# DeltaNet recurrence: merging the 32-wide block inverses with full 128-wide products, or with the non-zero blocks alone

## The chip, the cores and the metric

The kernel runs on one core of one Trainium2 chip. Times are device microseconds (us) of that core for one execution; lower is better. The time before is the median of three executions, 2446.55 us (2443.35 to 2447.3).

## The reference

One step of a two-layer decoder for 512 prompt tokens and 8 x 4 sample tokens, d_model 1024, all in fp32. Layer 0 has a pooling mixer, layer 1 a gated DeltaNet; each layer has two feed-forward networks around its mixer. The change lies in the DeltaNet's chunked recurrence, whose core is, for each of 16 heads and each chunk:

```python
lower = jnp.where(strict, jnp.einsum('bhnid,bhnjd->bhnij', kb, k) * decay, 0.0)
a_mat = eye + lower
t_mat = lax.linalg.triangular_solve(a_mat, eye, left_side=True, lower=True, unit_diagonal=True)
u = jnp.einsum('bhnij,bhnje->bhnie', t_mat, vb)
w = jnp.einsum('bhnij,bhnjd->bhnid', t_mat, kb * jnp.exp(gc)[..., None])
```

So a unit lower triangular matrix is inverted for each head and chunk. The kernel takes chunks of 128 tokens where the reference takes 64; the result is the same.

## The kernel before

The five engines each run their own stream, joined by semaphores. The DeltaNet part of all streams is written by one planner: `plan` is a list of slots, `put(at, step, g, c)` puts a step into slot `at`. In every slot each engine first does its share of a quarter of a projection unit (`quarter`, on PE 12 matmuls of 272 columns, fp32r, at L1341), then the steps of the slot in the order in which they were put. Heads go in 4 groups `g` of 4 heads (`h`), tokens in 4 chunks `c` of 128; so there are 16 chunks with n = 4g + c, each doing 4 heads at a time. PE executes strictly in program order, so a step that is short on PE brings the next quarter forward.

The inverse of a 128 x 128 matrix is made in two parts. The four 32 x 32 diagonal blocks are inverted on DVE for a whole group (step `solve`), written to DRAM (`x_blocks`, and transposed `u_blocks`, whose other blocks are zero) and read back as X and U, both block diagonal, [128, 4 heads, 128] (L810, L813). Then two merges follow: level 0 (`lv == 0`) makes two 64-wide inverses out of four 32-wide ones, level 1 one 128-wide out of the two. X is the inverse, U its transpose; only U is needed after level 1. `low` holds the transposed strictly lower matrix.

Each level has two steps:

- `level_z`: on PE at L1421, four fp32 matmuls, one per head, 128 x 128 by 128 columns, into PSUM bank E0. On DVE at L2656 the bank is multiplied by a mask (`halves[lv]`, from the constants) that leaves the blocks of this level, into Z.
- `level_ux`: on PE at L1430, four such matmuls of Z and U into bank E1, and at level 0 four more at L1434, of U and Z, into E0. On DVE at L2660 U minus E1 into U, and at level 0, at L2662, X minus E0 into X.

For a chunk whose base slot is b, `level_z` is in slots b and b + 4, `level_ux` in b + 2 and b + 6; the next chunk's base is b + 5. The finished U goes to `new_values` (L1460). The four small steps for the sample tokens (`s_products` at L1490, `s_inverse`, `s_level_z` at L1509, `s_state` at L1523 and others) use fp32 matmuls with narrow weights or few columns; they serve below as measures. Each fp32 matmul of 128 columns stands in the trace as two records, so "x8" at L1421 is four matmuls; a transpose stands as one.

Of the kernel before, what the change touches and what calls it, by code (L numbers as in the profile page):

```python
# [17 lines left out]
P = 128  # L18
# [30 lines left out]
GROUPS = 4  # L49
GROUP_UNITS = 12  # L50
BLOCK = 32
UB = CW - 1 + SEQ + NB * (CW - 1 + NS)
G, GC, KDEC, MBETA, BETA = range(5)

# [113 lines left out]
def build(nc, consts, I, O):  # L168
# [3 lines left out]
    ALU = mybir.AluOpType  # L172
    ctx = ExitStack()
    with ctx:
# [9 lines left out]
        cst = sb("cst", [P, consts.shape[1]])  # L184
# [2 lines left out]
        fix = cst[:, 256:256 + 64].rearrange("p (g t) -> p g t", g=4)  # L187
        ones = cst[:, 320:448]
        upto = cst[:, 448:576]
        halves = [cst[:, 576 + 128 * n:704 + 128 * n] for n in range(2)]  # L190
        upto4 = cst[0:32, 832:864]
        same4 = cst[0:32, 864:896]
        pairs4 = cst[0:32, 896:928]
# [86 lines left out]
        z_r = sem("z_r")  # L280
        up_ps = sem("up_ps")
        up_r = sem("up_r")
# [150 lines left out]
        low = carve(room, 0, CHUNKS, 4, P)  # L433
# [3 lines left out]
        U = [carve(room, 5632 + 512 * i, 4, P) for i in range(2)]  # L437
        X = [carve(room, 6656 + 512 * i, 4, P) for i in range(2)]
# [4 lines left out]
        Z = [carve(room, (11904, 21920)[i], 4, P) for i in range(2)]  # L443
# [586 lines left out]
        def _(pe):  # L1030
# [200 lines left out]
            for t, n in TT:  # L1231
                for kk in range(2):
# [3 lines left out]
                    for k in range(4):  # L1236
                        last = pe.transpose(aux[b % 2][:, k * n:(k + 1) * n], xt[0:n, t, (4 * kk + k) * P:(4 * kk + k + 1) * P],
                                            ident[0:n, 0:n])
# [56 lines left out]
            def delta():  # L1295
                C0, C1, E0, E1, E2, E3 = 0, 1, 2, 3, 4, 5
# [3 lines left out]
                def claim(bank, *emptied):  # L1300
                    for wait in held.get(bank, ()):
                        pe.wait_ge(*wait)
                    held[bank] = (emptied,)
# [51 lines left out]
                bank = [acc[1][:, 0, :], acc[1][:, 1, :]] + [a[:, :] for a in aux]  # L1355

                def part(b, h, rows_of=P, width=P):
                    return bank[b][0:rows_of, h * width:(h + 1) * width]

                for at in range(len(plan)):  # L1360
                    quarter(at)
                    for step, g, c in plan[at]:
                        n = CHUNKS * g + c
# [3 lines left out]
                        if step == "gate_rows":  # L1367
# [3 lines left out]
                            for t, rows_of in TT:  # L1371
                                last = pe.transpose(bank[C0][0:rows_of, t * 2 * HV:(t + 1) * 2 * HV], ba[:, t * P:t * P + rows_of],
                                                    ident[0:2 * HV, 0:2 * HV])
# [10 lines left out]
                        elif step == "tails":  # L1384
                            pe.wait_ge(tail_c, 2 * c + 2)
                            claim(C0, tail_r, c + 1)
                            for i in range(2):
                                last = pe.transpose(part(C0, i, 27), tailc[i], ident)
# [8 lines left out]
                        elif step == "decay_sum":  # L1397
# [3 lines left out]
                            for h in range(4):  # L1401
                                last = pe.transpose(part(C1, h), gates[:, GC, c, 4 * g + h:4 * g + h + 1].broadcast_to([P, P]), ident)
                            last.then_inc(gcb_ps, 1)
                        elif step in ("low_products", "att_products"):
# [4 lines left out]
                            for k in range(2):  # L1409
                                last = pe.matmul(part((C0, C1)[z], k), kv[:, k, 0, tok], kv[:, k, z, tok], start=True, stop=True)  # L1410
                            last.then_inc((low_ps, att_ps)[z], 1)
                        elif step == "level_z":
                            n, lv = CHUNKS * g + c // 2, c % 2
# [4 lines left out]
                                pe.wait_ge(up_r, 2 * n + 1)  # L1418
                            claim(E0, z_r, 2 * n + lv + 1)
                            for h in range(4):  # L1420
                                last = pe.matmul(part(E0, h), low[:, c // 2, h, :], X[n % 2][:, h, :], start=True, stop=True)  # L1421
                            last.then_inc(z_ps, 1)
                        elif step == "level_ux":
                            n, lv = CHUNKS * g + c // 2, c % 2
# [2 lines left out]
                                pe.wait_ge(u_in_r[n % 2], 16 * (n // 2 + 1))  # L1427
                            claim(E1, up_r, 2 * n + lv + 1)
                            for h in range(4):
                                last = pe.matmul(part(E1, h), Z[n % 2][:, h, :], U[n % 2][:, h, :], start=True, stop=True)  # L1430
                            if lv == 0:
                                claim(E0, up_r, 2 * n + 1)
                                for h in range(4):
                                    last = pe.matmul(part(E0, h), U[n % 2][:, h, :], Z[n % 2][:, h, :], start=True, stop=True)  # L1434
                            last.then_inc(up_ps, 1)
                        elif step == "keys_by_token":
                            claim(C0, kdec_r, n + 1)
                            for k in range(2):
                                last = pe.transpose(part(C0, k), kv[:, k, 0, tok], ident)
                            last.then_inc(kt_ps, 1)  # L1440
                        elif step == "right_side":
                            pe.wait_ge(v_in[n % 2], 16 * (n // 2 + 1))
                            claim(E2, rhs_r, n + 1)
                            if c == 0:
                                for h in range(4):
                                    last = pe.transpose(part(E2, h), vt[n % 2][:, h, :], ident)
                            else:
# [4 lines left out]
                                for h in range(4):  # L1452
                                    last = pe.matmul(part(E2, h), vt[n % 2][:, h, :], ident, start=False, stop=(h == 3))
                            last.then_inc(rs_ps, 1)
                        elif step == "new_values":
# [3 lines left out]
                            for h in range(4):  # L1459
                                last = pe.matmul(part(E1, h), U[n % 2][:, h, :], rhs[:, h, :], start=True, stop=True)  # L1460
                            last.then_inc(vn_ps, 1)
                        elif step == "outputs":
# [3 lines left out]
                            for h in range(4):  # L1466
                                last = pe.matmul(part(E2, h), kdec[:, h, :], vn[:, h, :], start=True, stop=True)
# [702 lines left out]
        def _(dve):  # L2170
# [322 lines left out]
            def delta():  # L2493
# [40 lines left out]
                def four(bank, rows_of=P, n=P):  # L2534
                    return bank[0:rows_of, 0:4 * n].rearrange("p (h i) -> p h i", h=4)
# [11 lines left out]
                for at in range(len(plan)):  # L2547
                    quarter(at)
                    split_next(at)
                    for step, g, c in plan[at]:  # L2550
# [98 lines left out]
                        elif step == "level_z":  # L2649
# [3 lines left out]
                                dve.wait_ge(up_ps, 2 * n + 1 if lv else 2 * n - 2)  # L2653
                            if g and c == 2:
                                dve.wait_ge(ds_s, 8 * g)
                            dve.tensor_tensor(Z[n % 2], four(e0), halves[lv].unsqueeze(1).broadcast_to([P, 4, P]), ALU.mult).then_inc(z_r, 1)  # L2656
                        elif step == "level_ux":
                            n, lv = CHUNKS * g + c // 2, c % 2
                            dve.wait_ge(up_ps, 2 * n + lv + 1)
                            last = dve.tensor_tensor(U[n % 2], U[n % 2], four(e1), ALU.subtract)  # L2660
                            if lv == 0:
                                last = dve.tensor_tensor(X[n % 2], X[n % 2], four(e0), ALU.subtract)  # L2662
                            last.then_inc(up_r, 1)
                        elif step == "keys_by_token":
                            dve.wait_ge(kt_ps, n + 1)
# [208 lines left out]
```

## Time and profile before

| | |
|---|---|
| median of 3 executions | 2446.55 us |
| span of the profiled execution | 2438.2 us |
| PE busy | 2323.7 us, 95% |
| DVE busy | 1615.7 us, 66% |
| ACT busy | 1107.1 us, 45% |
| POOL busy | 1081.0 us, 44% |
| mean granted TensorE clock | 0.979 |

The profile gives the profiled execution's own time as its span, 2438.2 us, from the first to the last instruction; the median of the timed executions is 8.35 us above it, which takes in what lies around the span. Matmuls are pipelined, so the ends of PE's records are modelled and overlap; what a group costs is read from start to start. The recurrence with its merges runs from about 1390 us to 1930 us.

### The profile page before, as it was taken

How to read it: one execution, taken by the hardware profiler on the slowest of the kernel's cores; microseconds unless marked ns; L12 is line 12 of the kernel's file. 1: busy time of each engine (PE TensorE's matmuls, PEld its weight loads, DVE VectorE, ACT ScalarE, POOL GpSimd, SP SyncE). 2: the span in 40 equal slices, each digit the busy share in tenths (PEclk: the TensorE clock that was granted, in tenths of full speed). 3: DMA queues.
4: the chain of work that ended last, by engine and by line, in shares of the span. 5: the costliest groups of instructions: out<-in, count | busy, mean ns of one | idle time of the engine just before them, and what ended most of it. 6: DMA issues, size and time to landing. Idle time of an engine off the chain costs nothing. (4 is left out here: it accounts for less than half of the span.)

```text
span 2438.2 us, 45181 instructions
## 1 busy us (share of the span) xinstructions
PE 2323.7 (95%) x17635; PEld 2230.1 (91%) x17635; DVE 1615.7 (66%) x2988; ACT 1107.1 (45%) x2320; POOL 1081.0 (44%) x833
## 2 busy tenths in 40 slices
PE   7999999699999999999988999999999998999998
PEld 6999999599999999999977898888987987999998
DVE  6776584878576588685744757567665347785584
ACT  4443354344343454443446454565554244443343
POOL 2665562066565546655631031130222532665562
PEclk9999999899999999999998999999999999999999
DMA  3232323022333312323222424435345242233322
GB/s 124 79 104 88 104 83 106 21 66 91 122 105 105 104 53 90 119 77 98 92 86 57 130 73 117 129 84 142 90 122 162 87 149 74 79 96 96 105 83 76
DMA packets 294605, 235.58 MB, mean 97 GB/s; under 512 B 37339, under 2 KB 284788, under 8 KB 294107
## 3 DMA queue, kind: packets, MB, share of 16 engines
q1 hardware_dynamic: 294395, 232.71, 31.3%
q8 instruction: 141, 2.31, 0.4%
q14 instruction: 69, 0.57, 0.1%
HBM read 207.20 MB, written 27.93 MB: 96 GB/s over the span
## 5 line engine op out<-in xcount | busy, mean ns | idle before, releaser
L892 POOL TENSOR_TENSOR w_l<-raw,w_h 128x512 fp32r<-128x512 f32 (+1 forms) x424 | 529.1, 1268 | 305.9 <-ACT w_h L1632 305.9
L892 POOL TENSOR_TENSOR w_l<-wsum,w_h 128x512 fp32r<-128x512 f32 x216 | 332.0, 1545 | 365.4 <-ACT w_h L1632 365.4
L1143 PE MATMUL acc<-hid,w_h 128*128 128x272 f32 x2432 | 462.9, 289 | 11.7 <-DVE y L2253 11.7
L1632 ACT ACTIVATE w_h<-raw 128x512 fp32r<-128x512 f32 (+1 forms) x576 | 323.1, 585 | 169.3 <-PE acc L1143 112.5
L1143 PEld LDWEIGHTS acc<-hid,w_h 128*128 128x128 f32 x2432 | 384.8, 189 | 13.2 <-issue 13.2
L1143 PE MATMUL acc<-hid,w_l 128*128 128x272 f32 x1216 | 350.7, 288 | 0.0
L1632 ACT ACTIVATE w_h<-wsum 128x512 fp32r<-128x512 f32 x216 | 134.9, 624 | 260.4 <-DVE wsum L2190 244.5
L2255 DVE TENSOR_TENSOR y<-acc,y 128x272 f32<-128x272 f32 x192 | 84.7, 441 | 253.8 <-PE acc L1143 231.1
L1143 PEld LDWEIGHTS acc<-hid,w_l 128*128 128x128 f32 x1216 | 230.2, 189 | 0.0
L1341 PE MATMUL acc<-hhi,dhi 128*128 128x272 f32 (+1 forms) x1040 | 197.0, 311 | 14.8 <-POOL hlo L1019 4.7
L2174 DVE TENSOR_TENSOR w_l<-raw,w_h 128x512 fp32r<-128x512 f32 x152 | 173.4, 1149 | 34.8 <-ACT w_h L1632 32.9
L1682 ACT ACTIVATE hid<-hidf 128x272 fp32r<-128x272 f32 x176 | 75.2, 427 | 266.6 <-DVE hidf L2380 192.3
L1125 PE MATMUL acc<-hlo,w_h 128*128 128x272 f32 x624 | 180.2, 289 | 0.0
L1125 PE MATMUL acc<-hhi,w_l 128*128 128x272 f32 x624 | 179.7, 288 | 0.0
L1341 PEld LDWEIGHTS acc<-hhi,dhi 128*128 128x128 f32 (+1 forms) x1040 | 149.1, 194 | 33.2 <-issue 15.4
L1125 PE MATMUL acc<-hhi,w_h 128*128 128x272 f32 x624 | 179.5, 288 | 0.0
L1341 PE MATMUL acc<-hlo,dhi 128*128 128x272 f32 (+1 forms) x1040 | 177.6, 292 | 1.4 <-POOL hlo L930 1.2
L1341 PE MATMUL acc<-hhi,dlo 128*128 128x272 f32 (+1 forms) x1040 | 177.3, 293 | 0.0
L1341 PEld LDWEIGHTS acc<-hlo,dhi 128*128 128x128 f32 (+1 forms) x1040 | 150.3, 192 | 2.9 <-POOL hlo L930 2.6
L1125 PE MATMUL aux<-t_l,w_h 128*128 128x272 f32 x528 | 152.9, 290 | 0.0
L1125 PE MATMUL aux<-hlo,w_h 128*128 128x272 f32 x528 | 152.9, 290 | 0.0
L1125 PE MATMUL aux<-t_h,w_h 128*128 128x272 f32 x528 | 152.7, 289 | 0.0
(334 smaller groups left out, 6127.2 us busy)
## 6 DMA issues: line engine op xcount, KB each, us to landing
raw<-in_w_ffn_gate_dram SPq DMA_DIRECT2D x44, 1024.0 KB, 5.1
raw<-in_w_ffn_up_dram SPq DMA_DIRECT2D x44, 1024.0 KB, 5.1
raw<-in_w_ffn_down_dram SPq DMA_DIRECT2D x48, 768.0 KB, 4.4
wraw<-in_dn_w_in_dram SPq DMA_DIRECT2D x48, 512.0 KB, 4.1
raw<-in_w_ffn_down_dram SPq DMA_DIRECT2D x16, 512.0 KB, 3.3
room<-in_state_delta_dram SPq DMA_DIRECT2D x16, 512.0 KB, 4.7
out_delta_sample_dram<-room SPq DMA_DIRECT2D x16, 512.0 KB, 3.6
wraw<-in_dn_w_out_dram SPq DMA_DIRECT2D x16, 512.0 KB, 4.9
```

The source lines that it names most:

```text
L892: pool.tensor_tensor(w_l[o % RING][:, 0:n, :], source(step, i), w_h[o % RING][:, 0:n, :].bitcast(F), ALU.subtract)\
L1125: last = pe.matmul(banks[b], w[o % RING][:, k, :], h[:, k, :], start=(k == 0 and n == 0), stop=(k == HK4 - 1 and n == 2))
L1143: last = pe.matmul(acc[m][:, hf, 0:HT], w[o % RING][:, k % HK4, :], hid[:, k, z, cols(hf)], start=(k == 0 and j == 0), stop=(k == step.til ...
L1341: mm = pe.matmul(into[0:width, hf, 0:HT], w[s][:, kw, 0:width], a[:, ka, cols(hf)], start=(k == first and i == 0), stop=(k == last and i = ...
L1632: act.activation(w_h[o % RING][:, 0:n, :], source(step, i), ACT.Copy).then_inc(op_hi, 1)
L1682: act.activation(hid[:, tile, 0, cols(hf)], hidf[:, s, :], ACT.Copy).then_inc(hid_hi, 1)
L2174: dve.tensor_tensor(w_l[o % RING][:, 0:n, :], source(step, i), w_h[o % RING][:, 0:n, :].bitcast(F), ALU.subtract).then_inc(lo_dve, 1)
L2255: dve.tensor_tensor(yt, src, yt, ALU.add).then_inc(comb, 1)
```

## The change

The products at both levels touch only the blocks that are not zero. The mask constants are no longer used (they are still loaded).

- `level_z`, level 0: for each head two matmuls, for block rows 32 to 63 and 96 to 127: weights `low` 128 x 32, moving X 128 x 32, 32 columns out, at PSUM partitions 32 and 96, packed 32 columns per head. DVE copies 128 x (4 x 32) into Z.
- `level_z`, level 1: for each head one matmul, weights 64 x 64 (rows 0 to 63), 64 moving columns, out at PSUM partitions 64 to 127. DVE copies 64 x (4 x 64).
- `level_ux`, level 0: for each head three matmuls of weights 128 x 32 by 32 columns, out at PSUM partitions 0, 64 (for U) and 32 (for X), all in bank E1; bank E0 is no longer claimed. DVE has three multiplications by -1 of 32 x (4 x 32), which write the new blocks of X and U.
- `level_ux`, level 1: for each head one matmul of weights 64 x 64 (rows 64 to 127) by 64 columns, out at partitions 0 to 63. DVE has one multiplication by -1 of 64 x (4 x 64).

The matmuls of a chunk go from 20 to 28. Slots, waits and semaphores stay as they are, save the claim on E0.

```diff
@@ -1418,7 +1418,13 @@
                                 pe.wait_ge(up_r, 2 * n + 1)
                             claim(E0, z_r, 2 * n + lv + 1)
                             for h in range(4):
-                                last = pe.matmul(part(E0, h), low[:, c // 2, h, :], X[n % 2][:, h, :], start=True, stop=True)
+                                if lv == 0:
+                                    for r in (BLOCK, 3 * BLOCK):
+                                        last = pe.matmul(bank[E0][r:r + BLOCK, h * BLOCK:(h + 1) * BLOCK], low[:, c // 2, h, r:r + BLOCK],
+                                                         X[n % 2][:, h, r - BLOCK:r], start=True, stop=True)
+                                else:
+                                    last = pe.matmul(bank[E0][HALF:P, h * HALF:(h + 1) * HALF], low[0:HALF, c // 2, h, HALF:P],
+                                                     X[n % 2][0:HALF, h, 0:HALF], start=True, stop=True)
                             last.then_inc(z_ps, 1)
                         elif step == "level_ux":
                             n, lv = CHUNKS * g + c // 2, c % 2
@@ -1427,11 +1433,16 @@
                                 pe.wait_ge(u_in_r[n % 2], 16 * (n // 2 + 1))
                             claim(E1, up_r, 2 * n + lv + 1)
                             for h in range(4):
-                                last = pe.matmul(part(E1, h), Z[n % 2][:, h, :], U[n % 2][:, h, :], start=True, stop=True)
-                            if lv == 0:
-                                claim(E0, up_r, 2 * n + 1)
-                                for h in range(4):
-                                    last = pe.matmul(part(E0, h), U[n % 2][:, h, :], Z[n % 2][:, h, :], start=True, stop=True)
+                                if lv == 0:
+                                    to = slice(h * BLOCK, (h + 1) * BLOCK)
+                                    for r in (BLOCK, 3 * BLOCK):
+                                        pe.matmul(bank[E1][r - BLOCK:r, to], Z[n % 2][:, h, 0:BLOCK], U[n % 2][:, h, r:r + BLOCK],
+                                                  start=True, stop=True)
+                                    last = pe.matmul(bank[E1][BLOCK:HALF, to], U[n % 2][:, h, BLOCK:HALF], Z[n % 2][:, h, 0:BLOCK],
+                                                     start=True, stop=True)
+                                else:
+                                    last = pe.matmul(bank[E1][0:HALF, h * HALF:(h + 1) * HALF], Z[n % 2][HALF:P, h, BLOCK:BLOCK + HALF],
+                                                     U[n % 2][HALF:P, h, HALF:P], start=True, stop=True)
                             last.then_inc(up_ps, 1)
                         elif step == "keys_by_token":
                             claim(C0, kdec_r, n + 1)
@@ -2653,13 +2664,20 @@
                                 dve.wait_ge(up_ps, 2 * n + 1 if lv else 2 * n - 2)
                             if g and c == 2:
                                 dve.wait_ge(ds_s, 8 * g)
-                            dve.tensor_tensor(Z[n % 2], four(e0), halves[lv].unsqueeze(1).broadcast_to([P, 4, P]), ALU.mult).then_inc(z_r, 1)
+                            if lv == 0:
+                                dve.tensor_copy(Z[n % 2][:, :, 0:BLOCK], four(e0, P, BLOCK)).then_inc(z_r, 1)
+                            else:
+                                dve.tensor_copy(Z[n % 2][HALF:P, :, BLOCK:BLOCK + HALF], four(e0, P, HALF)[HALF:P]).then_inc(z_r, 1)
                         elif step == "level_ux":
                             n, lv = CHUNKS * g + c // 2, c % 2
                             dve.wait_ge(up_ps, 2 * n + lv + 1)
-                            last = dve.tensor_tensor(U[n % 2], U[n % 2], four(e1), ALU.subtract)
                             if lv == 0:
-                                last = dve.tensor_tensor(X[n % 2], X[n % 2], four(e0), ALU.subtract)
+                                new = four(e1, P, BLOCK)
+                                dve.tensor_scalar(X[n % 2][BLOCK:HALF, :, 0:BLOCK], new[BLOCK:HALF], -1.0, None, ALU.mult)
+                                for r in (BLOCK, 3 * BLOCK):
+                                    last = dve.tensor_scalar(U[n % 2][r - BLOCK:r, :, r:r + BLOCK], new[r - BLOCK:r], -1.0, None, ALU.mult)
+                            else:
+                                last = dve.tensor_scalar(U[n % 2][0:HALF, :, HALF:P], four(e1, P, HALF)[0:HALF], -1.0, None, ALU.mult)
                             last.then_inc(up_r, 1)
                         elif step == "keys_by_token":
                             dve.wait_ge(kt_ps, n + 1)
```

`HALF` is 2 * BLOCK = 64.

## Rows read from the trace of the kernel before

The page and the answers are of the one profiled execution. "128*32 128x64" on PE is weights of 128 rows x 32 columns and 64 moving columns on 128 rows.

**Rows 1.** The page, busy time of each engine

```profile
PE 2323.7 (95%) x17635; PEld 2230.1 (91%) x17635; DVE 1615.7 (66%) x2988; ACT 1107.1 (45%) x2320; POOL 1081.0 (44%) x833
```

**Rows 2.** Stretches: us, PE, PEld, DVE, ACT, POOL busy, granted clock, DMA share

```profile
1390.00:1490.00 100.00, 96.28 (x775) 90.64 (x773) 59.73 (x83) 56.61 (x123) 29.56 (x28) 1.00 0.32 92
...
sum 620.00, PE 597.15 PEld 545.21 DVE 366.06 ACT 303.33 POOL 168.00; mean PE 85.31 PEld 77.89 DVE 52.29 ACT 43.33 POOL 24.00
```

**Rows 3.** Chain that ended last, 1385 to 1480: start us, us, what

```profile
1401.92 0.89 PE aux L1421 x8
...
1405.65 0.22 PE acc L1439 x2
...
1407.36 0.89 PE aux L1430 x8
1408.25 0.89 PE aux L1434 x8
1409.14 0.22 PE acc L1388 x2
...
1444.62 0.70 DVE room L2671
```

**Rows 4.** PE in order of time: start us, us, what; narrow groups among wide ones

```profile
1477.06 0.66 PE L1341 MATMUL acc<-hlo,dhi 128*128 128x272 f32 x4
1477.65 0.41 PE L1490 MATMUL acc<-x 128*32 128x64 f32 x4
1477.99 0.77 PE L1341 MATMUL acc<-hhi,dhi 128*128 128x272 f32 x4
1478.60 0.66 PE L1341 MATMUL acc<-hhi,dlo 128*128 128x272 f32 x4
...
1489.10 0.65 PE L1341 MATMUL acc<-hlo,dhi 128*128 128x272 f32 x4
1489.68 0.43 PE L1509 MATMUL aux<-spare 32*32 32x32 f32 x8
1490.05 0.71 PE L1410 MATMUL acc<-x 128*128 128x128 f32 x4
1490.52 0.75 PE L1341 MATMUL acc<-hhi,dhi 128*128 128x272 f32 x4
1491.10 0.66 PE L1341 MATMUL acc<-hhi,dlo 128*128 128x272 f32 x4
...
1494.61 1.85 PE L1523 MATMUL aux<-room 128*128 128x8 f32 x16
```

**Rows 5.** PE groups by form, 1250 to 1950: busy us, mean ns of one record

```profile
L1490 PE MATMUL acc<-x 128*32 128x64 f32 x16 | 1.6, 225 | 0.0
...
L1509 PE MATMUL aux<-spare 32*32 32x32 f32 x24 | 1.3, 194 | 0.0
```

**Rows 6.** DVE groups by form, 1250 to 2000

```profile
L2660 DVE TENSOR_TENSOR room<-room,aux 128x512 f32<-128x512 f32 x32 | 22.0, 688 | 50.8 <-PE aux L1434 40.2 <-PE aux L1430 10.6
...
L2644 DVE TENSOR_TENSOR stat<-stat 64x256 f32<-64x256 f32 x3 | 1.2, 416 | 0.1
L2713 DVE TENSOR_TENSOR spare<-spare,aux 128x128 f32<-128x128 f32 x4 | 1.1, 277 | 1.2 <-PE aux L1523 1.2
```

**Rows 7.** What PE waited for, 1380 to 2010: total us, times, longest

```profile
PE aux L1544 <- DVE room L2717: 3.0, 3, 1.2
PE acc L1388 <- DVE room L2671: 2.6, 3, 0.9
```

**Rows 8.** Stretches of 4 us, columns as in rows 2

```profile
1496.00:1500.00 4.00, 4.00 (x37) 4.00 (x37) 0.63 (x4) 0.00 (x0) 0.00 (x0) 1.00 1.13 274
1524.00:1528.00 4.00, 4.00 (x15) 2.70 (x14) 3.05 (x8) 3.93 (x13) 0.00 (x0) 0.57 0.00 0
1528.00:1532.00 4.00, 4.00 (x13) 2.50 (x12) 3.15 (x13) 0.84 (x3) 0.00 (x0) 0.50 0.02 5
1532.00:1536.00 4.00, 4.00 (x20) 3.61 (x20) 0.86 (x1) 2.68 (x4) 0.57 (x2) 0.65 0.89 187
```

More of the change, by code:

```diff
@@ L51 @@
 BLOCK = 32
+HALF = 2 * BLOCK
 UB = CW - 1 + SEQ + NB * (CW - 1 + NS)
@@ L189, in build @@
         upto = cst[:, 448:576]
-        halves = [cst[:, 576 + 128 * n:704 + 128 * n] for n in range(2)]
         upto4 = cst[0:32, 832:864]
```

## The prediction

> **What bounds the kernel now.** I read the busy times first: PE is busy 95% of the span, DVE 66%, ACT and POOL less than half [rows 1]. That is a mean over stages, so I then took the stretches in which the merges run: from 1390 to 2010 us PE is busy 597.15 of 620 us and idle 22.85 us, and in its first 100 us it is busy 96.28 at the full granted clock while DVE is busy 59.73 [rows 2]. Third, the chain that ended last: from 1385 to 1480 us it goes from PE group to PE group, the merges among them with their whole length (0.89 us for each group of eight records), and touches another engine at few points, such as DVE L2671 [rows 3]. Fourth, what PE waited for: DVE at L2671 for 2.6 us in three waits, DVE at L2717 for 3.0 us in three [rows 7]. The reader is to see that PE's own queue sets the time here, and that nothing but PE time removed from it, or one of those few waits, can shorten the run. The DVE's share of the change counts only where PE waits for DVE.
>
> **Does the time removed from PE come back elsewhere?** A merge group stands between quarters of 12 matmuls at L1341, 1.49 us each [rows 3]. The DVE work that follows a level has two slots, so two such quarters, before PE asks for it, and it becomes shorter too. The idle times in [rows 7] are latencies of a chain that begins on PE itself (a product on PE, then DVE, then PE again), so they move with PE and neither grow nor shrink. I count no loss.
>
> **PE, what is removed.** Per chunk there are five groups of four full matmuls: `level_z` at both levels, `level_ux` at both, and the second set of level 0 (L1434). Each costs 0.89 us [rows 3], so 5 x 0.89 = 4.45 us per chunk, and 71.2 us for 16 chunks. That is 111 ns per record.
>
> **PE, what is added.** Two terms: what a narrow record costs, and what it costs to go from wide to narrow weights and back. Both come from the narrow groups that the kernel has already [rows 4, 5].
> - Pitch. L1509 has eight records of 32 x 32 weights and 32 columns, 0.43 us from the first start to the last end [rows 4]; less 0.194 for one record [rows 5], over 7, its pitch is 34 ns. L1490 has four records of 128 x 32 weights and 64 columns: 0.41 us less 0.225, over 3, is 62 ns, and I take 63. The wide ones have 111 ns. So the pitch follows the larger of the two widths, 32, 64 and 128, with about 8 ns on top.
> - Switch. Around L1509: from the start of the quarter's last third (1489.10) to the second third of the next (1491.10) are 2.00 us. Less two thirds of a quarter at 0.50 [rows 3], less four records of L1410 at 0.111 (0.44), 0.56 is left; less 8 x 0.034, 0.29 us is not explained by records. Around L1490: 1478.60 - 1477.06 = 1.54, less 1.00, less 4 x 0.063, leaves 0.29. Both have about 0.09 us ahead of the narrow group and the rest after it. I take 0.28 us for a pair of switches.
>
> Then a chunk costs:
> - `level_z`, level 0: 8 matmuls, 16 records x 34 ns + 0.28 = 0.82 us, instead of 0.89.
> - `level_ux`, level 0: 12 matmuls, 24 records x 34 ns + 0.28 = 1.10 us, instead of 1.78.
> - `level_z`, level 1: 8 records x 63 ns + 0.28 = 0.78 us, instead of 0.89.
> - `level_ux`, level 1: the same, 0.78 instead of 0.89.
> The sum is 3.48 instead of 4.45: 0.97 us less per chunk, **15.5 us less for 16**. So most of the arithmetic that is left out is not won: the multiplications fall to a fraction, but the records rise from 40 to 56 per chunk, and four pairs of switches cost 1.12 us.
>
> No group shares a slot border with another narrow one (the slots b, b + 2, b + 4, b + 6 with b in steps of 5, each behind its own quarter; the narrow sample steps come in later slots), so each pays its own pair.
>
> **The unknowns on PE.** No row has 128 x 32 weights with 32 columns, nor narrow outputs that change from one strip of PSUM partitions to another, record by record, nor 64 x 64 weights. The pitch of the 40 records at level 0 lies between 34 ns (L1509, the same widths but 32 rows) and 63 ns (L1490, the same 128 rows but 64 columns). I take 34, since what differs between L1509 and L1490 besides the rows is the columns, and the pitch of the wide records shows that columns set it. At 63 ns the chunk costs 40 x 0.029 = 1.16 us more than that: 0.19 us more than before the change, 3 us in all. For 64 x 64 I take L1490's 63 ns, whose columns are as many; the bounds are 34 (L1509) and 111 ns (the wide groups), 16 x 0.029 = 0.46 us less and 16 x 0.048 = 0.77 us more per chunk, so 7 us less and 12 us more in all, and both ends stay within the range. The switch could be less: L1388, a transpose with 27-column weights, costs 0.22 us for two just as the 128-wide L1439 [rows 3], so narrow columns alone need not cost a switch. If the level 0 groups have none, 0.56 us more is saved per chunk, 9.0 in all; if no group has one, 1.12 us, 17.9 in all.
>
> The Trainium skill, TensorEngine Tiling (Array Packing), section Key Properties, says that a change of tiling mode, but not of the tile, drains TensorE. By that rule the 0.29 us are this drain, and strips within a group cost nothing; the rows agree on the first, and show nothing on the second. The same page, section Instruction Overhead, gives each matmul some 60 cycles whatever its columns. Charged for each of a record's two passes that is an estimate of 50 ns a record, against 34 at L1509; by it the level 0 groups would take 0.64 us more per chunk, and the saving would be 5 us. The measured 34 ns speaks against it.
>
> **DVE.** Removed per chunk: five operations of 128 x 512 at 0.69 us [rows 6], 3.44 us. Added: a copy of 128 elements per partition and three multiplications of 128 elements (0.28 each, by L2713), a copy and a multiplication of 256 (0.42 each, by L2644): 1.96 us. DVE is relieved of 1.5 us per chunk, 24 us in all. Nearly all lies beside PE. It shows only where PE waits for L2671, which stands behind L2660 in DVE's queue: 2.6 us in three waits, each shortened by at most 0.69 - 0.42 = 0.27 us. I count 0.8 us. That the three small operations are three and not two costs nothing, since `level_z` of level 1 asks two quarters later. The claim on E0 that goes was never what PE waited for.
>
> **The sum.** 15.5 + 0.8 = 16.3 us less. The profiled execution would go from 2438.2 to 2421.9; the median of the runs stands 8.35 us above the span, so 2446.55 - 16.3 = **2430.3 us**. With +-6 us for the pitches and switches that the rows hardly fix, the forecast's own range is 2423 to 2438.
>
> **The rivals.**
> 1. *The strips are free of the switch.* For: the transposes of [rows 3]. Against: L1490, with 128 rows and 32 columns, has its 0.29 us. The saving would be 25 to 34 us: 2413 to 2422 us.
> 2. *A record at level 0 has a floor well above 34 ns, since each of its two passes has one.* For: no row with 128 rows and 32 columns of weights is quicker than 63 ns. Against: L1509's 34 ns. Midway, at 48 ns, 40 x 0.014 x 16 = 9 us more than forecast, 2439 us; at 63 ns 2446.55 + 3 - 0.8 = 2449 us. I take the upper half of that, no change that can be told, as its result. The Trainium skill's 60 cycles, above, are of this kind.
> 3. *Each change of strip inside a group costs a switch.* This is the way to slower. At level 0, 8 matmuls alternate between partitions 32 and 96, and 12 go round 0, 64 and 32: 20 changes a chunk. A single switch is half of 0.28, so 20 x 0.14 = 2.8 us more per chunk, less the 0.97 saved: 16 x 1.83 = 29 us more, 2475 us. It turns to slower from 0.05 us a change. Against it: nothing but that the two switches which rows show are between shapes; no row changes strips.
> 4. *The granted clock falls more often, since the groups do less.* It is at its lower level, 1.2 of 2.4 GHz, for most of the 12 us from 1524, just after a wait of 1.2 us for L2717: granted shares 0.57, 0.50 and 0.65 [rows 7, 8], so 5.1 us lost. Four such falls stand in the recurrence, this one being the first. From four more on, the saving is gone; with one more in every second chunk it is 2446.55 + 8 x 5.1 - 16.3 = 2471 us. Against it: 16 records of 8 columns (L1523, 1.85 us) do as little, stand in the stretch from 1494 us four times [rows 4], and the clock stays at 1.00 [rows 8].
> 5. *The PE time saved turns into idle time* before L1402 or behind the next transfer: no change, about 2446. Against it: the waits for DVE in [rows 7] are short, 1.2 us at most, and all idle time of PE in 620 us is 22.85 [rows 2].
>
> **How the numbers follow.** The forecast has 0.60, rival 1 0.14, rival 2 0.12, rival 5 0.02, rival 3 0.08, rival 4 0.04. A difference of 0.2% (4.9 us) is about what a measurement of this kernel can tell from no change. Faster by more than that: 0.60 + 0.14 = 0.74; within: 0.12 + 0.02 = 0.14; slower: 0.08 + 0.04 = 0.12. The range takes in rival 1 but its extreme end and rival 2, and leaves out rivals 3 and 4: 2415 to 2449 us.
>
> **What would show it.** In the profile after, L1421 and L1430 should have 0.82 us and 1.10 us groups at level 0, and 0.78 at level 1, read from start to start with the next quarter; the first third after each should come about 0.1 us late. If the level 0 groups take 1.2 and 1.8 us, it is rival 2; if some 2 us or more, rival 3; if 0.5 and 0.8, rival 1. DVE's busy time should fall by 24 us, PE's idle time from 1390 on stay near 23 us, and the waits for L2671 shrink. More than four stretches of low granted clock would be rival 4. The prediction is wrong as a whole if PE's time falls as said and the end doesn't come earlier.

## The result

The changed kernel took 2412.88 us (median of four, 2409.08 to 2419.47) against 2444.95 us before on the same chip (median of four): a ratio of 0.9877, 95% interval 0.9859 to 0.9895, so by the ratio 30 us faster. The forecast was 2430.3 us, 16.3 us faster, and the range began at 2415: the direction was right, the size was not. The changed kernel was measured twice more beside the one before: 2419.74 against 2442.88 (0.9901, 0.988 to 0.9921) and 2419.96 against 2442.11 (0.9902, 0.9881 to 0.9922). By the ratios of the three it is 24 to 30 us faster, and the first was at the lucky end; the later two lie inside the forecast's range, but their gain, some 24 us, is still nearly half as much again as the forecast's.

The page of the changed kernel, busy time of each engine, and its stretch of 600 us from the first merge on (us, PE, PEld, DVE, ACT, POOL busy, granted clock, DMA share):

```profile
PE 2292.3 (95%) x17891; PEld 2186.8 (91%) x17891; DVE 1598.9 (66%) x3004; ACT 1107.1 (46%) x2320; POOL 1081.2 (45%) x833
```

```profile
1386.00:1986.00 600.00, 573.55 (x4809) 509.91 (x4808) 350.07 (x740) 304.85 (x672) 168.28 (x147) 0.97 0.43 124
```

PE and DVE have fallen by 31.4 and 16.8 us against [rows 1]; PE is busy 95.6% of this stretch, against 96.3% of its like before [rows 2]. DVE's busy time fell by less than the 24 us forecast, though its durations came out as forecast (below). Some 1.5 us of that are operations that overlap, so that their durations can't simply be added; the rest is spread over other DVE work, and its cause stays open.

Where the time left is seen best in one line: the projection matmuls at L1341, which enclose the whole recurrence. From the by-line view, the times at which the first and the last started, before and after:

```profile
L1341 PE MATMUL acc<-hhi,dhi x1040: 282/288/596, 1256.0 to 2025.6; 128*128 128x272 f32 x171, 128*32 128x272 f32 x3
```

```profile
L1341 PE MATMUL acc<-hhi,dhi x1040: 282/288/596, 1254.7 to 1997.5; 128*128 128x272 f32 x171, 128*32 128x272 f32 x3
```

From first to last it was 769.6 us and is 742.8, so 26.8 us less; of the 28.5 us by which the span fell, only 1.7 lie outside the recurrence. In the two later profiles of the changed kernel this stretch is 743.5 and 747.2 us. It is a closer measure than the time of a run, since the stretches of low clock in the feed-forward networks lie outside it, and I use it beside the times; those within it still move it. What the engines did in it, before and after, columns as above:

```profile
1256.00:2025.60 769.60, 721.58 (x5366) 659.20 (x5365) 454.15 (x909) 378.17 (x831) 190.06 (x168) 0.97 0.40 113
```

```profile
1254.70:1997.50 742.80, 691.67 (x5622) 617.53 (x5622) 436.30 (x925) 378.00 (x831) 189.99 (x168) 0.97 0.41 117
```

PE's busy time fell by 29.9 us, and its idle time rose from 48.0 to 51.1 us.

The groups of the first chunk in order of time (start us, us, what):

```profile
1388.76 0.66 PE L1341 MATMUL acc<-hlo,dhi 128*128 128x272 f32 x4
1389.35 0.45 PE L1423 MATMUL aux<-room 128*32 128x32 f32 x16
1389.72 0.77 PE L1341 MATMUL acc<-hhi,dhi 128*128 128x272 f32 x4
1390.33 0.67 PE L1341 MATMUL acc<-hhi,dlo 128*128 128x272 f32 x4
...
1392.36 0.67 PE L1341 MATMUL acc<-hlo,dhi 128*128 128x272 f32 x4
1392.95 0.22 PE L1439 MATMUL aux<-room 128*32 128x32 f32 x2
...
1393.21 0.20 PE L1441 MATMUL aux<-room 128*32 128x32 f32 x1
...
1393.94 0.66 PE L1341 MATMUL acc<-hhi,dlo 128*128 128x272 f32 x4
...
1395.94 0.66 PE L1341 MATMUL acc<-hlo,dhi 128*128 128x272 f32 x4
1396.54 0.68 PE L1426 MATMUL aux<-room 64*64 64x64 f32 x8
...
1397.75 0.67 PE L1341 MATMUL acc<-hhi,dlo 128*128 128x272 f32 x4
```

Read from start to start as in the prediction, with two thirds of a quarter (1.00 us) taken off: `level_z` of level 0 (L1423) 1390.33 - 1388.76 - 1.00 = 0.57 us, `level_ux` of level 0 (L1439 and L1441) 1393.94 - 1392.36 - 1.00 = 0.58, `level_z` of level 1 (L1426) 1397.75 - 1395.94 - 1.00 = 0.81; the second group of level 1 has the same shape. The forecast had 0.82, 1.10 and 0.78. The sum per chunk is 2.77 us instead of 4.45, so 1.68 us less and 26.9 us for 16 chunks. That this is the 26.8 us of the stretch almost exactly is in part luck, since PE's busy time fell by 3 us more and its idle time took as much back. One reason for the difference is that the first chunk is not quite like the others: a group that stands directly beside another step's matmuls saves more. L1402 with a level 1 group, for example, went from 1.33 to 1.19 us, 0.14 us less instead of 0.08. Read over all chunks, the groups save about 28 us.

What is quicker is the pitch at level 0. The 16 records of L1423 take 0.45 us, the last one 0.20 (a mean of 201 ns by form): 0.25 / 15 = 17 ns. The 24 of L1439 and L1441 start from 1392.95 to 1393.21: 0.26 / 23 = 11 ns. I had taken 34 from L1509 [rows 5]. No row shows either value, but 34 / 2 and 34 / 3 are 17 and 11, and the first group goes over two strips of PSUM partitions, the second over three. (A strip is a block of 32 PSUM partitions, here from 0, 32, 64 or 96 on.)

### The profile page after: what moved, and what is told of

Same layout as the page of the kernel before. It is cut to its first block and busy times, and to the rows that moved or that the text cites. A ratio compares the mean times of both kernels' runs of the same rounds, so it can differ in the third digit from the quotient of the medians.

```text
span 2409.7 us, 45709 instructions
## 1 busy us (share of the span) xinstructions
PE 2292.3 (95%) x17891; PEld 2186.8 (91%) x17891; DVE 1598.9 (66%) x3004; ACT 1107.1 (46%) x2320; POOL 1081.2 (45%) x833
## 5 line engine op out<-in xcount | busy, mean ns | idle before, releaser
L1341 PE MATMUL acc<-hhi,dhi 128*128 128x272 f32 (+1 forms) x1040 | 198.0, 312 | 13.3 <-POOL hlo L1019 4.0
L1341 PE MATMUL acc<-hlo,dhi 128*128 128x272 f32 (+1 forms) x1040 | 177.5, 292 | 1.3 <-POOL hlo L930 1.2
L1341 PEld LDWEIGHTS acc<-hhi,dhi 128*128 128x128 f32 (+1 forms) x1040 | 149.4, 194 | 31.7 <-issue 14.2
L1341 PE MATMUL acc<-hhi,dlo 128*128 128x272 f32 (+1 forms) x1040 | 177.7, 294 | 0.0
L1341 PEld LDWEIGHTS acc<-hlo,dhi 128*128 128x128 f32 (+1 forms) x1040 | 150.2, 192 | 2.9 <-POOL hlo L930 2.5
```

The lines of the kernel that those rows point to most:

```text
L1341: mm = pe.matmul(into[0:width, hf, 0:HT], w[s][:, kw, 0:width], a[:, ka, cols(hf)], start=(k == first and i == 0), stop=(k == last and i = ...
```

## The experiments

The edits are shortened: arguments that stay the same, and lines told in words, are left out.

**One strip after the other.** Does the pace come from going from strip to strip, or is a record of 128 x 32 weights just that quick?

```diff
-for h in range(4):
-    for r in (BLOCK, 3 * BLOCK):
+for r in (BLOCK, 3 * BLOCK):
+    for h in range(4):
         pe.matmul(bank[E0][r:r + BLOCK, ...], low[..., r:r + BLOCK], X[..., r - BLOCK:r])
```

and the same in `level_ux` of level 0, with the four products for X last.

> The changed kernel with one thing altered: at level 0 the matmuls of one strip of PSUM partitions follow each other (four heads at 32, then four at 96; then four at 0, four at 64, four at 32), where the changed kernel goes from strip to strip with each matmul. Work, count, shapes and the DVE are the same. Theory A (narrow outputs in different strips overlap, each strip alone has 34 ns per record): the 16 records of level_z go from 17 to about 34 ns apart, the 24 of level_ux from 11 to about 34, so 0.27 + 0.55 = 0.8 us more per chunk, 13 us in all, about 2426 us. Theory B (a record of 32 columns of weights over 128 rows is just quick, wherever its output lies): no change, 2413 us.

It took 2426.7 us (2425.84 to 2428.83), ratio 0.994 (0.9925 to 0.9955), 7 to 14 us above the three medians of the changed kernel. (The changed kernel did not run beside this one or the next three, so their times meet it only through the kernel before; the groups in the traces don't need that detour.) Its `level_z` group in order of time, and the line at L1341:

```profile
1391.21 0.66 PE L1341 MATMUL acc<-hlo,dhi 128*128 128x272 f32 x4
1391.80 0.59 PE L1422 MATMUL aux<-room 128*32 128x32 f32 x16
1392.32 0.77 PE L1341 MATMUL acc<-hhi,dhi 128*128 128x272 f32 x4
1392.93 0.67 PE L1341 MATMUL acc<-hhi,dlo 128*128 128x272 f32 x4
```

```profile
L1341 PE MATMUL acc<-hhi,dhi x1040: 282/288/596, 1257.1 to 2007.9; 128*128 128x272 f32 x171, 128*32 128x272 f32 x3
```

The group costs 1392.93 - 1391.21 - 1.00 = 0.72 us instead of 0.57; `level_ux` likewise costs 0.88 instead of 0.58. That is 0.45 us per chunk, 7.2 us, and the stretch is 750.8 us, 8.0 more than the changed kernel's. Only the order differs, so the strips overlap: theory B falls.

Theory A expected 13 us. The mean pitch here is (0.59 - 0.20) / 15 = 26 ns, not 34, but this is no pace of a single strip: the two strips of the group still overlap where they meet. The end of `level_ux` shows it, where the third strip (L1440) follows the second (L1436):

```profile
1395.86 0.22 PE L1440 MATMUL aux<-room 128*32 128x32 f32 x1
1395.88 0.20 PE L1436 MATMUL aux<-room 128*32 128x32 f32 x1
1395.91 0.20 PE L1440 MATMUL aux<-room 128*32 128x32 f32 x1
1395.92 0.20 PE L1436 MATMUL aux<-room 128*32 128x32 f32 x1
1395.94 0.20 PE L1440 MATMUL aux<-room 128*32 128x32 f32 x1
1395.95 0.20 PE L1436 MATMUL aux<-room 128*32 128x32 f32 x1
1395.97 0.32 PE L1440 MATMUL aux<-room 128*32 128x32 f32 x5
```

Three records of L1436 are still to come when L1440 begins, and the two take turns. Within one strip the trace has 31 or 32 ns from record to record (1395.91, 1395.94, 1395.97 at L1440), and 53 between a strip's first two; the mean over a strip's eight records is (53 + 6 x 32) / 7 = 35 ns, which is the 34 of L1509, whose records start 52 and then 31 or 32 ns apart. In the changed kernel too, each strip keeps its 32 ns, and the next strip's record starts 6 or 7 ns behind it. So my 34 was right for one strip, and the whole error at L1423 and L1439 is the overlap; this order gives back only about half of it, since three of a strip's eight records still run beside the next strip's.

**Two halves at level 1.** If strips overlap, the 64 x 64 products should too, if heads alternate between the halves.

```diff
+to = HALF * (1 - h % 2)
-pe.matmul(bank[E0][HALF:P, h * HALF:(h + 1) * HALF], low[0:HALF, c // 2, h, HALF:P], X[n % 2][0:HALF, h, 0:HALF])
+pe.matmul(bank[E0][to:to + HALF, h // 2 * HALF:(h // 2 + 1) * HALF], low[0:HALF, c // 2, h, HALF:P], X[n % 2][0:HALF, h, 0:HALF])
```

and the same in `level_ux`; DVE has two operations of 64 x 128 in place of one of 64 x 256.

> The changed kernel, but at level 1 the heads alternate between the two halves of the PSUM partitions (64 to 127 and 0 to 63), with two DVE operations of 64 x 128 where there was one of 64 x 256, which move the heads of the other half to their rows. Theory A: the eight 64 x 64 records go from 65 to about 33 ns apart, 0.26 us less in each of two groups, 8 us in all for 16 chunks, about 2405 us; the DVE operations, 0.28 against 0.42 us each, cost nothing that shows. Theory B: no change, 2413 us, or 1 us more.

2412.34 us (2404.47 to 2417.05), ratio 0.9876 (0.9854 to 0.9899). The group at level 1, and the line at L1341:

```profile
1404.73 0.66 PE L1341 MATMUL acc<-hlo,dhi 128*128 128x272 f32 x4
1405.32 0.45 PE L1427 MATMUL aux<-room 64*64 64x64 f32 x8
1405.70 0.77 PE L1341 MATMUL acc<-hhi,dhi 128*128 128x272 f32 x4
1406.31 0.66 PE L1341 MATMUL acc<-hhi,dlo 128*128 128x272 f32 x4
```

```profile
L1341 PE MATMUL acc<-hhi,dhi x1040: 282/288/596, 1262.2 to 2000.0; 128*128 128x272 f32 x171, 128*32 128x272 f32 x3
```

The group costs 1406.31 - 1404.73 - 1.00 = 0.58 us instead of 0.81, mean pitch (0.45 - 0.22) / 7 = 32 ns instead of 65. The stretch is 737.8 us, 5.0 less. Theory A holds for a second shape. The time itself cannot tell it from the changed kernel (0.9877, 0.9901 and 0.9902).

**DVE as busy as before.** Each of the four DVE steps of a chunk gets one more copy from PSUM, into a part that nobody reads, for example

```diff
+dve.tensor_copy(Z[n % 2][:, :, HALF:P], four(e0, P, HALF))
 dve.tensor_copy(Z[n % 2][:, :, 0:BLOCK], four(e0, P, BLOCK)).then_inc(z_r, 1)
```

> The changed kernel with DVE given its old load back: ahead of each signal of a level one more copy from PSUM into a part that nobody reads (256 elements at level 0, 128 at level 1, for each of the two steps), about 1.4 us per chunk, 22 us in all. If the gain is PE's alone: at most 1 us slower than the changed kernel, 2413 to 2414 us. If DVE's shorter share gave part of the gain (the 3 us that the PE groups don't cover), 3 us or more slower, 2416 us.

2417.79 us (2416.02 to 2420.09), ratio 0.9905 (0.9889 to 0.9922). Its 600 us from the first merge on, columns as above:

```profile
1390.00:1990.00 600.00, 572.47 (x4816) 510.27 (x4815) 373.33 (x804) 305.19 (x673) 170.64 (x148) 0.98 0.44 125
```

DVE is busy 373.33 us instead of 350.07, 23 us more, and the stretch at L1341 is 741.2 us (1258.5 to 1999.7), no longer than the changed kernel's 742.8. By the time alone it would be unclear: 2417.79 is above the 2414 us expected, but lies between the changed kernel's three medians. The stretch, and PE's idle time in it (51.5 us against 49.7 to 53.0), say that the DVE work that went was beside PE.

**Level 1 as before, level 0 as changed.**

> The changed kernel with level 1 as before: full 128-wide products, the mask, the full subtraction; level 0 as changed. By the trace a 64 x 64 group costs 0.80 us from start to start (8 x 0.065 and 0.28 for two switches) against 0.89 of a full one: 0.09 x 2 x 16 = 2.9 us slower, about 2416 us. If the switches of level 1 are dearer than read (a rival: they are hidden in the next quarter), no difference or faster than 2413 us.

```diff
-pe.matmul(bank[E0][HALF:P, ...], low[0:HALF, c // 2, h, HALF:P], X[n % 2][0:HALF, h, 0:HALF])
+pe.matmul(part(E0, h), low[:, c // 2, h, :], X[n % 2][:, h, :])
```

with the full product at `level_ux`, the mask and the full subtraction back. 2418.03 us (2417.67 to 2420.05), ratio 0.9905 (0.989 to 0.9919). The projection matmuls, at L1342 here, start from 1256.9 to 2003.8: the stretch is 746.9 us, 4.1 more than the changed kernel's 742.8, though no more than its three profiles differ. So level 1 gives about 3 of the 27 us: 0.08 us a group by the arithmetic, 2.6 us in all. Level 0 gives the rest, and of that four fifths come from `level_ux`, whose two full groups (1.78 us) became one of 0.58.

**Is the constant the switch?** Three groups of 16, 24 and 8 records leave 0.57 - 16 x 0.017 = 0.30, 0.58 - 24 x 0.011 = 0.32 and 0.81 - 8 x 0.065 = 0.29 us beside their records, as L1490 and L1509 did. Two kernels test whether that is the way from wide to narrow and back. Both add one full matmul to `level_ux` of level 0:

```diff
 for h in range(4):
     ...
+    if h == 1:
+        last = pe.matmul(bank[E1][:, 3 * P:4 * P], ident, ident, start=True, stop=True)
```

in the first behind the second head, in the second behind the last (`h == 3`). The changed kernel ran beside them (`after_again`).

> The changed kernel itself, once more, beside the three others of this call on the same chip, so that they can be compared with each other. All theories: 2413 us, within the 3 us by which the stretches of low clock differ from run to run.

> The changed kernel with one added fp32 matmul of 128 x 128 by 128 columns (identity, into an unused part of the bank) in the level 0 level_ux of each chunk, after the second of four heads, so that PE goes narrow, wide, narrow. If a pair of switches costs 0.28 to 0.31 us, as I read it from three groups: 0.22 for the matmul and 0.30 for the pair, 0.52 x 16 = 8.3 us more than the changed kernel, of which 4.8 us over the next kernel (wide at the end). If the 0.3 us are something else (the change from fp32r to fp32, paid once per group): as the next kernel.

> The control for the one before: the same added matmul, but behind the last head, next to the wide quarter, so that no pair of switches is added. 0.22 x 16 = 3.5 us more than the changed kernel.

The times are 2419.74 us (2416.24 to 2420.9) for the changed kernel, 2424.06 (2421.25 to 2426.15) with the wide one in the middle and 2421.16 (2411.05 to 2426.3) with it at the end; the last spreads too far to rank, and the first is 4.3 us above the changed kernel where 8.3 were expected. The groups settle it: the changed kernel, then wide in the middle, then wide at the end.

```profile
1395.33 0.67 PE L1341 MATMUL acc<-hlo,dhi 128*128 128x272 f32 x4
...
1396.92 0.66 PE L1341 MATMUL acc<-hhi,dlo 128*128 128x272 f32 x4
```

```profile
1397.16 0.67 PE L1341 MATMUL acc<-hlo,dhi 128*128 128x272 f32 x4
...
1398.01 0.49 PE L1444 MATMUL aux<-cst 128*128 128x128 f32 x2
...
1399.29 0.66 PE L1341 MATMUL acc<-hhi,dlo 128*128 128x272 f32 x4
```

```profile
1392.06 0.67 PE L1341 MATMUL acc<-hlo,dhi 128*128 128x272 f32 x4
...
1393.04 0.49 PE L1444 MATMUL aux<-cst 128*128 128x128 f32 x2
...
1393.87 0.66 PE L1341 MATMUL acc<-hhi,dlo 128*128 128x272 f32 x4
```

From the third of the quarter ahead to the second behind are 1.59, 2.13 and 1.81 us. The wide matmul costs 0.22 us at the end and 0.54 in the middle: a pair of switches is 0.32 us. That is the term as I had it (0.28), and it is there for 32 columns of weights over 128 rows. The Trainium skill, TensorEngine Tiling (Array Packing), section Key Properties, has a change of mode drain TensorE and a change of tile not. The trace fits both, by the price and not by anything that shows the drain itself: 0.32 us for the change of shape, and none for the change of strip at L1423 and L1439, where neighbours start 17 and 11 ns apart on average. The stretches are 743.5 us for the changed kernel, 751.4 with the wide one in the middle, as expected, and 742.6 with it at the end, where 3.5 us more were expected; the last is taken apart below.

**32 rows at level 0.** Do the 128 rows matter?

```diff
-low[:, c // 2, h, r:r + BLOCK], X[n % 2][:, h, r - BLOCK:r]
+low[r - BLOCK:r, c // 2, h, r:r + BLOCK], X[n % 2][r - BLOCK:r, h, r - BLOCK:r]
```

and so on for the three products of `level_ux`.

> The changed kernel with 32 rows instead of 128 in every product of level 0 (weights 32 x 32, the block that isn't zero), so that row groups differ too; count, columns, strips and order are the same. So far one strip has 26 ns per record of 128 x 32 weights (e1), and 32 x 32 ones at row 0, column 0 have 34 (L1509). If the rows don't matter and the strips set the pace: 17 and 11 ns as in the changed kernel, no change. If 32-row weights are slower by themselves: 34 divided by the strips, up to 0.1 us a group, 3 us in all, 2416 us. If differing row groups overlap further: 0.1 us a group less, 3 us faster, 2410 us.

```profile
1392.02 0.66 PE L1341 MATMUL acc<-hlo,dhi 128*128 128x272 f32 x4
1392.61 0.44 PE L1423 MATMUL aux<-room 32*32 32x32 f32 x16
1392.98 0.77 PE L1341 MATMUL acc<-hhi,dhi 128*128 128x272 f32 x4
1393.59 0.67 PE L1341 MATMUL acc<-hhi,dlo 128*128 128x272 f32 x4
```

1393.59 - 1392.02 - 1.00 = 0.57 us, the same as with 128 rows; 2417.36 us (2413.7 to 2419.78), beside 2419.74, and a stretch of 744.5 us beside 743.5. Rows don't matter here, and row groups that differ give no further overlap when the strips already do. (What was expected still set 26 ns against 34; as shown above, the two are one pace.)

**Both together.**

> The changed kernel with both edits tried before: 32 rows at level 0 (no difference expected, as in e5) and at level 1 the heads alternating between the two halves of the PSUM partitions. In the trace that alternation took the recurrence, first to last projection matmul, from 743 to 738 us. Expected: the level 1 groups at 33 ns per record and 0.5 us, the recurrence at 738 us, and the time 5 us under the changed kernel's beside it, if the stretches of low clock don't hide it (they moved the changed kernel by 7 us between two calls).

> The changed kernel beside the one before, on the same chip: 2413 to 2420 us, recurrence 743 us.

```profile
L1341 PE MATMUL acc<-hhi,dhi x1040: 282/288/597, 1256.1 to 1989.1; 128*128 128x272 f32 x171, 128*32 128x272 f32 x3
```

```profile
L1341 PE MATMUL acc<-hhi,dhi x1040: 282/288/597, 1262.6 to 2009.8; 128*128 128x272 f32 x171, 128*32 128x272 f32 x3
```

2408.66 us (2403.34 to 2410.39), ratio 0.9855 (0.9837 to 0.9874), beside 2419.96 (2412.32 to 2426.1) for the changed kernel: this version beats both. The stretches are 733.0 and 747.2 us. By the groups 2 x 16 x (0.81 - 0.58) = 7.4 us should lie between them, and 14.2 do.

**The stretches taken apart.** Each trace also says how long PE was idle in its stretch and how long the clock was at its lower level. "Work" below is an estimate from them: PE's busy time less half of what of it fell at the lower level, 1.2 instead of 2.4 GHz. "By the groups" is what the groups above give against the changed kernel, for 16 chunks. All in us.

| | stretch | PE idle | lower clock | work | against changed | by the groups |
|---|---|---|---|---|---|---|
| before | 769.6 | 48.0 | 47.8 | 699.2 | +30.0 | +28 |
| changed, three profiles | 742.8, 743.5, 747.2 | 51.1, 49.7, 53.0 | 51.2, 54.6, 54.6 | 669.1, 668.8, 669.7 | | |
| strips in turn | 750.8 | 51.7 | 51.2 | 675.8 | +6.6 | +7.2 |
| two halves | 737.8 | 51.1 | 54.6 | 661.6 | -7.6 | -7.4 |
| DVE as before | 741.2 | 51.5 | 44.4 | 669.5 | +0.3 | 0 |
| level 1 full | 746.9 | 50.8 | 51.2 | 672.4 | +3.2 | +2.6 |
| wide in the middle | 751.4 | 47.4 | 58.0 | 677.6 | +8.4 | +8.6 |
| wide at the end | 742.6 | 53.2 | 34.1 | 674.1 | +4.9 | +3.5 |
| 32 rows | 744.5 | 50.5 | 54.6 | 668.5 | -0.7 | 0 |
| both together | 733.0 | 49.9 | 47.8 | 661.3 | -7.9 | -7.4 |

Taken so, the changed kernel's three profiles agree to 0.9 us where their stretches differ by 4.4, and every experiment comes out within 1.5 us of its groups. Of the 14.2 us between the last two stretches, 8.4 are work, 3.1 idle time and the rest the lower clock. The kernel with the wide matmul at the end was not slower because its clock happened to be low for 34 us instead of some 54.

## Why the prediction was wrong

**What bounds the kernel** was right: in the stretch PE's busy time fell by 29.9 us and the time by 26.8, and giving DVE its load back changed nothing that could be told.

**The pitch was the step that failed.** In "The unknowns on PE" I wrote that no row changes strips, and then set the bounds of the pitch at 34 and 63 ns, the two rows at hand, both from groups that stay in one strip. A new form that no row shows needs a bound below the nearest row as well, and I gave none. Measured are 17 ns at L1423 and 11 at L1439: 16 x 0.017 + 24 x 0.023 = 0.82 us less per chunk, 13 us in all, all of it at level 0 and on the good side. I had named the change of strip only as a danger (rival 3, at a chance of 0.08) and not as a gain. The 34 ns themselves were right for records that follow each other in one strip (35 in the first experiment); what the term lacked is that strips run beside each other, each at its own pace, so that two strips halve the mean pitch and three make a third of it. Putting the strips in turn gives back 7.2 of the 13 us, and the other part is the overlap that this order leaves at each border between strips.

**The switch was right**, 0.28 forecast, 0.32 measured, and so were the level 1 groups (0.78 and 0.81). The slight excess takes some 2 us back.

**Rival 1 gave the right time for a wrong reason.** Its 2413 to 2422 us hold all three medians (the first, 2412.88, at their edge), but it said that strips cost no switch, and the pair of kernels with the wide matmul shows that they do. Had I accepted it on the total, I would have carried a false rule away. **Rival 2** falls by the pitch, and **rival 3** by the absence of any cost for a change of strip, and by its sign. **Rival 5** came in a small part: 3 us of the time saved on PE turned into idle time, as told below.

**DVE.** The durations were right:

```profile
L2670 DVE COPY room<-aux 64x256 f32<-64x256 f32 x16 | 6.8, 428 | 10.1 <-PE aux L1426 9.9
L2680 DVE TENSOR_SCALAR room<-aux 64x256 f32<-64x256 f32 x16 | 6.7, 417 | 5.2 <-PE aux L1444 4.8
L2668 DVE COPY room<-aux 128x128 f32<-128x128 f32 x16 | 4.6, 286 | 8.8 <-PE aux L1423 8.8
L2676 DVE TENSOR_SCALAR room<-aux 32x128 f32<-32x128 f32 x16 | 4.5, 283 | 21.8 <-PE aux L1441 21.7
```

0.29, 0.28 and 0.42 us, as the rows of L2713 and L2644 said [rows 6]. The 0.8 us that I let PE gain from them did not come: the wait for what is now L2689 is 2.6 us in three, as before [rows 7]. It begins at PE's own L1450, not in DVE's queue, which my sentence put it in.

**"I count no loss" was wrong in one place.** What PE waited for after, 1380 to 2010:

```profile
PE aux L1571 <- ACT room L2083: 5.8, 2, 3.2
...
PE acc L1388 <- DVE room L2689: 2.6, 3, 0.9
PE aux L1555 <- DVE room L2735: 1.8, 3, 1.0
```

The first of these lines is new. At the last `s_update` of a group of heads PE asks for what ACT spreads at L2083, and now has to wait; PE and then ACT in order of time:

```profile
1534.42 3.78 PE L1571 MATMUL aux<-room 32*128 32x512 f32 x4 [3.23 <-ACT room L2083]
```

```profile
1531.03 0.74 ACT L2048 ACTIVATE room<-room 128x640 f32<-128x640 f32 x1 [4.53 <-DMA o_scratch<-room]
...
1531.94 1.26 ACT L2083 ACTIVATE room<-room,cst 32x128 f32<-32x128 f32 x4
```

ACT stands at L2048 for 4.53 us, until the transfer to o_scratch has landed, and the spread that PE wants is queued behind it. This is a latency that doesn't begin on PE, and in the kernel before PE came late enough: ACT waited 1.83 us for that transfer, until 1542.09, and PE came to its last `s_update` only at 1545.64, without a wait. Most of the 12 us from 1524 it had run at the lower clock [rows 8], which may be why it came so late; no run shows that by itself. The wait of 3.23 us, and one of 2.59 in the next group of heads, stand, to within 0.1 us, in every profile of the changed kernel; the fall of the clock at 1524 us is gone, and one follows at 1534, during the wait. PE's idle time from the first merge to the end of the recurrence is 28.3 us of 611 instead of 25.2 of 638, so about 3 us more. The stretches of low clock moved, but in the sum they are worth little here: in the stretch of L1341 PE was busy at the lower level for 44.8 us before and 45.2 after. **Rival 4** did not come: the granted clock is 1.00 in the 100 us from 1386, where PE's groups became thin, and by the sign that I had set there are four falls from the first merge on, as before (four and five in the later two profiles).

## What to carry to other kernels

When small fp32 products are cut to their non-zero blocks, what the new groups cost PE is the number of records times a pitch, plus about 0.3 us for each way from wide weights to narrow ones and back; the arithmetic saved counts for little. Order such products so that neighbours write different strips of PSUM partitions (a mean of 17 ns with two strips and 11 with three, against 34 with one; 32 against 65 for 64 x 64). To put narrow groups next to each other rather than each between wide ones should save further pairs of switches; no run here tried that. Where a form is not in the trace, bound it on the good side too, and read the sum of a group from start to start. A mean pitch over a mixed group is not the pace of a part of it: look at the starts before you divide. And where runs differ by a few microseconds, take idle time and low clock out of the stretch before you compare.

## What the runs showed of the hardware

- Matmuls of 32 columns of weights and 32 moving columns, fp32, two records each: within one strip a record each 32 ns, whether it runs alone or beside other strips; 6 or 7 ns between neighbours in different strips. As a mean per record 34 ns in one strip (L1509), 17 alternating over two, 11 over three. For 64 x 64: a mean of 65 ns in one half, 32 alternating.
- The overlap is to be seen in the starts: in the first experiment the first record of the last strip (L1440, 1395.86 us) starts ahead of three records of the strip before it (L1436, from 1395.88 us) that stand earlier in the program. So "strictly in program order", as I put it of PE ahead of the prediction, holds for records of one strip, not between strips.
- 32 or 128 rows of weights made no difference to a group (0.57 us both).
- From wide to narrow weights and back: 0.32 us, by one matmul moved within a group.
- The same kernel's medians in three measurements lay 7 us apart (2412.9 to 2420.0), which is as much as several of the edits tried here; the stretch of the recurrence moved by 4.4 us. The spans of the three profiled executions, 2409.7, 2413.8 and 2422.1 us, go with mean granted clocks of 0.980, 0.976 and 0.974.
